# A hybrid retention and convolution block on eight cores: two row loads, the prefix steps and the conv stage's transposes are rescheduled

### What does this kernel compute?

```python
u = rmsnorm(h, norm1_w) * (1 + sc1) + sh1
q, k, v, og, cb, cc, cx, ga, gb = split(u @ w_in)
ret = head_groupnorm(retention(rotary(q), rotary(k) * d**-0.5, v))
y_ret = (silu(og) * ret) @ w_ret_out
y_conv = (cb * causal_conv3(cc * cx)) @ w_conv_out
h = h + g1 * ((sigmoid(ga) * y_ret + sigmoid(gb) * y_conv) @ w_o)
u2 = rmsnorm(h, norm2_w) * (1 + sc2) + sh2
h = h + g2 * (square(relu(u2 @ w_ff1)) @ w_ff2)
return rmsnorm(h, final_norm_w)
```

### Which lines change?

Main pairs 9 and 10 are loaded when the third prefix pair has been scaled, and no longer after the sixth and the seventh; pairs 11 and 12 are loaded at the places they had. The transposes of prefix tiles 4 to 7 all stand at step 3 (before: steps 2 and 3). `p_m` follows `p_k` by three tiles (before: four), so one call fewer stands behind the loop. The ring is opened by one buffer at steps 3, 6 and 9 (before: 4, 7 and 10). In the conv stage's first 12 groups, four calls of `m_tpart` in every four groups stand 2, 1, 1 in the second to fourth group (before: 1, 1, 2), and one of the first two evicts on VectorE.

```diff
--- before.py
+++ after.py
@@ -606,7 +606,10 @@
             kind, t = pairs[n_next[stage]]
             n_next[stage] += 1
             (x_sq, x_rs, x_sc)[stage](kind, t)
-            if stage == 2 and 6 <= n_next[2] < 10:
+            if stage == 2 and n_next[2] == 3:
+                pair_load()
+                pair_load()
+            if stage == 2 and 8 <= n_next[2] < 10:
                 pair_load()
 
         pair_load()
@@ -646,9 +649,9 @@
                 pair_do(2)
             if n_next[1] < n_next[0]:
                 pair_do(1)
-            if t >= 4:
-                p_m(t - 4, range(4), MA)
-            for kp in {2: (0, 1), 3: (2, 3), 5: (0,), 6: (1,), 7: (2, 3)}.get(t, ()):
+            if t >= 3:
+                p_m(t - 3, range(4), MA)
+            for kp in {3: (0, 1, 2, 3), 5: (0,), 6: (1,), 7: (2, 3)}.get(t, ()):
                 p_tpart(1 if t < 4 else 2, kp, 2 + kp % 2, "act")
             if g == 2:
                 p_tpart(3, i, 2, "act")
@@ -660,7 +663,7 @@
                 S.op("dve", lambda e: e.tensor_copy(out=uTh[:, :, :].rearrange("p (a b) m -> p a b m", a=2),
                                                     in_=Z[:, 6:8, :].rearrange("p a (b m) -> p a b m", b=4)[:, :, :, 510:512]),
                      reads=[uT_key(3, k) for k in R8], writes=["uTh"])
-            if t in (4, 7, 10):
+            if t in (3, 6, 9):
                 ring_open(rstate["limit"] + 1)
             if t == 10:
                 cload(kdec[:, :], kdec_d, "kdec")
@@ -689,7 +692,6 @@
         for t in range(12):
             p_m(t, [4], [2])
         norm_tail()
-        p_m(12, range(4), MA)
         m_tpart(0, 0, 1, "dve")
         for t in range(12):
             p_m(t, [5], [3])
@@ -788,11 +790,11 @@
                     n = c_groups[0]
                     c_groups[0] += 1
                     if n < 12:
-                        if n % 4 == 3:
-                            m_tpart(1 + n // 4, 2, nbank(), "act")
-                            m_tpart(1 + n // 4, 3, nbank(), "act")
-                        elif n % 4 > 0:
-                            m_tpart(1 + n // 4, n % 4 - 1, nbank(), "act")
+                        if n % 4 == 1:
+                            m_tpart(1 + n // 4, 0, nbank(), "act")
+                            m_tpart(1 + n // 4, 1, nbank(), "dve")
+                        elif n % 4 > 1:
+                            m_tpart(1 + n // 4, n % 4, nbank(), "act")
                         if n in (4, 6):
                             norm_tail()
                     elif n >= 17 and n % 2 == 1 and mod_list:
```

### What did one profiled run look like?

One profiled execution on the slowest core, in us unless ns is written; L12 is line 12 of the kernel. 1 busy time (PEld: TensorE's weight loads), 2 busy tenths in 40 slices (PEclk: granted clock), 3 DMA queues, 4 the chain that ended last, 5 costly groups with the idle time before them and its releaser, 6 DMA issues.

```text
span 1314.3 us, 19099 instructions; the slowest of 8 cores (1299.8 to 1314.3 us)
## 1 busy us (share of the span) xinstructions
PE 1227.0 (93%) x6320; PEld 581.8 (44%) x6320; DVE 506.4 (39%) x949; ACT 436.8 (33%) x738; POOL 492.9 (38%) x503
## 2 busy tenths in 40 slices
PE   2487899999999999999899999989999999999997
PEld 0243444444444455555444444444444444444443
DVE  5455455677422157776216333420000451000145
ACT  2264354221211147777531222333320113331011
POOL 1367100000000058887656222246640136663012
PEclk9789999999999999999999999999999999999999
DMA  9868900486765140000681332995454549945223
GB/s 175 215 159 169 156 6 1 64 122 80 106 79 64 24 58 1 1 2 1 108 134 17 96 112 81 212 200 87 75 86 66 112 152 173 140 65 86 51 92 125
DMA packets 86017, 123.31 MB, mean 94 GB/s; under 512 B 4640, under 2 KB 69152, under 8 KB 85920
## 3 DMA queue, kind: packets, MB, share of 16 engines
q0 software_dynamic: 67632, 70.26, 39.0%
q1 hardware_dynamic: 15984, 43.43, 10.4%
q10 hardware_dynamic: 2304, 8.39, 1.7%
HBM read 175.54 MB, written 16.78 MB: 146 GB/s over the span
## 4 chain that ended last, share of the span: by engine, by line
PE 84%; DMA 5%; DVE 3%; issue 2%; ACT 2%; POOL 2%; SPq 1%; DVEq 0%; POOLq 0%; ACTq 0%
PE PS L306 82%; DMA ring<-w_in 4%; PE PS L477 1%; DMA scr<-x_main 1%; DMA h1s<-scr 1%; ACT X L485 1%; SPq L238 1%; POOL ring L1127 0%; DVE AR L980 0%; PE PS L1018 0%; ACT Z L485 0%; DVE scr L437 0%; POOL grs L993 0%; POOL Z L1118 0%; PE PS L942 0%
## 5 line engine op out<-in xcount | busy, mean ns | idle before, releaser
L306 PE MATMUL PS<-X,ring 128*128 128x512 bf16 x2560 | 572.3, 381 | 10.6 <-ACT scr L1042 6.2
L306 PEld LDWEIGHTS PS<-X,ring 128*128 128x128 bf16 x2560 | 250.1, 98 | 311.8 <-issue 19.8
L306 PE MATMUL PS<-ring,Z 128*128 128x512 bf16 x896 | 208.2, 387 | 12.7 <-DMA ring<-w_in 7.7
L306 PEld LDWEIGHTS PS<-ring,Z 128*128 128x128 bf16 x896 | 88.3, 99 | 120.8 <-issue 23.3
L1278 DVE TENSOR_TENSOR AR<-PS,G_t 128x512 f32<-128x512 f32 x16 | 11.1, 692 | 294.9 <-PE PS L306 294.9
L1259 ACT ACTIVATE scr<-PS 128x512 f32<-128x512 f32 x128 | 76.2, 597 | 145.3 <-PE PS L306 90.1
L306 PE MATMUL PS<-Y,ring 128*128 128x512 bf16 x512 | 121.2, 382 | 0.0
L306 PE MATMUL PS<-ring,X 128*128 128x512 bf16 x512 | 117.8, 379 | 2.0 <-DVE AR L980 2.0
L306 PE MATMUL PS<-ring,Y 128*128 128x512 bf16 x512 | 113.4, 379 | 0.0
L1262 POOL TENSOR_TENSOR Z<-scr 128x512 bf16<-128x512 f32 x64 | 66.2, 1039 | 43.4 <-ACT scr L1259 38.0
L1262 POOL TENSOR_TENSOR Y<-scr 128x512 bf16<-128x512 f32 x64 | 66.6, 1041 | 36.9 <-ACT scr L1259 31.3
(11 more groups left out here) (164 smaller groups left out, 1345.0 us busy)
## 6 DMA issues: line engine op xcount, KB each, us to landing
ring<-w_ff POOLq DMA_DIRECT2D x32, 1024.0 KB, 8.5
ring<-w_in POOLq DMA_DIRECT2D x17, 1024.0 KB, 19.9
scr<-x_main SPq DMA_DIRECT2D x29, 512.0 KB, 6.1
ring<-w_ada POOLq DMA_DIRECT2D x12, 1024.0 KB, 12.1
h1s<-scr SPq DMA_DIRECT2D x16, 512.0 KB, 3.5
scr<-h1s SPq DMA_DIRECT2D x32, 256.0 KB, 4.7
y<-scr ACTq DMA_DIRECT2D x16, 512.0 KB, 4.6
scr<-x_pre SPq DMA_DIRECT2D x8, 512.0 KB, 13.8
```

Of the source, the lines that this page charges most:

```text
L306: S.op("pe", lambda e: e.matmul(out, lhsT, rhs, start=start, stop=stop), reads=list(lkeys) + list(rkeys), writes=[okey])
```

### How long did it take before?

| what | value |
|---|---|
| time, median of 3 (lowest to highest) | 1321.45 us (1319.44 to 1321.9) |
| the profiled execution's own time | 1315.84 us |
| its span on the slowest core (all cores) | 1314.3 us (1299.8 to 1314.3) |
| TensorE matmul (PE) busy | 1227.0 us, 93% |
| VectorE (DVE), ScalarE (ACT), GpSimd (POOL) busy | 506.4, 436.8, 492.9 us |
| queue of software DMA, share of 16 engines | 39.0% |
| chain that ended last, PE's share | 84% |

### What was predicted before the run?

The prediction took TensorE to set the end, so that its waits between 50 and 230 us, where removed, are time gained. Its terms, 2 + 3 + 1 + 2.5 = 8.5 us, gave 1313 us, range 1305 to 1320 us.

### Faster or slower?

Change in run time: -0.59%.

| what | before | after |
|---|---|---|
| time, median of 9 runs each | 1319.39 us | 1313.64 us |
| ratio of the times (95% interval) | 1 | 0.9941 (0.9924 to 0.9959) |
| time of the profiled execution | 1315.84 us | 1311.37 us |
| its span on the slowest core (all cores) | 1314.3 us (1299.8 to 1314.3) | 1309.7 us (1300.3 to 1309.7) |
| from the first key product to the conv stage, median of 8 cores | 99.7 us | 96.75 us |

The kernel became faster by 0.59% (0.41 to 0.76%), or 7.8 us (5.4 to 10.0). The medians are of all nine runs, while the ratio leaves out two runs after (1410.67 and 1535.15 us) in which one die's cores had a mean granted clock of 0.81 to 0.90, so the two do not give the same difference. The last two rows of the table are worked out from the timelines of PE on all eight cores; the last one runs to where the 13th group's products go on after their waits.

The account below looks back on a forecast made before the run.

Parts of the forecast that it names:

- Third term: Conv stage: of TensorE's 4.4 us waiting on ScalarE's evictions, 2.5 us goes, with two evictions, not four, before each new block.
- First term: Prefix step 2: transposes wait 5.59 us for the fourth prefix pair's scaling; filling that wait with products keeps 2 us.
- Second term: Main transpose at 132.90 us: loading pairs 9 and 10 early cuts 3 us of the 7.12 us wait behind the thirteenth pair.
- 1 us of clock: The 16 products behind the 7.12 us wait took 5.50 us on a lowered clock; a shorter wait may keep 1 us.
- The way to a slower kernel: Early main rows and earlier weights crowd prefix rows in flight; loads land some 6 us later, steps slip: about 1327 us.

### Why was the prediction right, and where it was wrong?

The forecast was 1313 us, 8.5 us less than the 1321.45 us known then; measured were 1313.64 us and a ratio of 0.9941, 7.8 us less (5.4 to 10.0). The sum came out, but not from the terms that it was made of: of 6 us forecast ahead of the conv stage about 1 us shows, and the conv stage gave nearly twice its 2.5 us. That the sum came so close is in part luck.

**The main cause is the conv stage.** With the transposes of that stage alone at their new places the kernel took 0.9953 of the time before (0.9930 to 0.9976), and with everything but that 1.0005 (0.9977 to 1.0033). Over cores whose mean granted clock stayed at 0.97 or more (undisturbed cores), the conv stage alone made a core's span 4.7 us (3.7 to 5.7) shorter, everything but that 1.3 us (0.4 to 2.3). The stage's first twelve groups, with the 13th group's waits, shortened from 76.8 to 72.4 us (medians of eight cores). With two of every four transposes done in the second group, two evictions and no longer four stand on ScalarE in front of the next block's products. This holds with all evictions on ScalarE (72.3 us); one eviction given to VectorE at the old places left 74.5 us or more, against 75.1 us in the kernel before on cores that kept their clock. So the spreading does most of it, not the engine. The timed runs of these two kernels, 0.9965 and 0.9980 of the time before, are too noisy to tell them apart.

**Third term, the conv stage: right mechanism, too small.** The prediction took 2.5 us of the 4.4 us that PE waited for ScalarE's evictions there. The waits fell by only 1.8 us, less than that, but it left out two things that a total of waits doesn't show: a product that stands alone behind a wait shows 0.38 us against 0.22 in a row, which is about 1 us for six of them, and after the long wait the granted clock fell. In the profile before, 41 products then took 10.70 us against 9.01, 1.7 us more. Together they make about 4.4 us. The last piece is not in every core: with the old places of the transposes 16 of 30 undisturbed cores in four kernels' profiles lost clock there (6 of 8 in the kernel before), with the new places 2 of 22 in three.

**First term, the wait at step 2: little kept.** The prediction kept 2 us from filling the wait for the fourth prefix pair. The key product and the row product did move into that wait, but four transposes in a row now waited for ScalarE's evictions (1.24 and 0.32 us), so the next prefix transposes (tiles 8 to 11, at 81.92 us after and 81.39 before) began only 0.5 us sooner, counted from the first key product. At the end of the loop's products PE was 1.0 us sooner on core 3 (119.02 - 51.99 = 67.03 us against 119.14 - 51.06 = 68.08 us), and gave it back: its wait for the last key product's eviction grew from between 2.0 and 2.5 us to between 2.9 and 5.4 us over the cores. The first main transposes stood at 70.2 us after the first key product in both kernels (medians of eight cores). With these steps alone the time was 1.0006 of that before (0.9978 to 1.0033); undisturbed cores were 1.0 us shorter, in an interval that holds zero. The prediction stopped at the wait that it filled and did not follow PE to the next one.

**Second term, the early main rows: its premise was wrong.** The prediction said that loading pairs 9 and 10 early takes 2 MB out of the crowded stretch and counted 3 us, and 1 us of clock. The loads were early before: the sync engine began to issue all four row tiles at 58.45 us, right behind the third prefix pair's scaling, which freed the last two of their buffers and ended at 55.83 + 1.88 = 57.71 us; its queue held nothing else between the two places in the program. The Trainium skill, in "Trainium Architecture — The Big Picture", section "Inside one NeuronCore", says that each engine has its own instruction stream and that they meet only through semaphores; this trace agrees, with the load at 58.45 us while the old place stood behind the sixth pair's scaling, which began at 78.88 us. The wait behind the thirteenth pair did shrink, from 7.12 to 2.61 us on the slowest cores and from 4.7 to 2.2 us in the median of eight; on three cores it had been only 2.1 to 2.4 us before. The 1 us of clock came and went: the 16 products behind that wait took 3.62 us and no longer 5.50, the 12 behind the grown wait ahead of it 4.72 us and no longer 2.75 (slowest cores). What shrinks the wait seems to be the weights' loads, which GpSimd issues one step earlier: with the ring alone opened earlier its median was 2.0 us, and in five profiles with the ring as before 2.6 to 5.4 us, on cores that no slow pair touched. But in that kernel the first main transposes came 1.9 us later and the last 1.3 us sooner, at a time of 1.0008 of that before (0.9971 to 1.0045). That fits contention that moved to other row pairs.

**What stays open.** What the part ahead of the conv stage is worth is known only roughly. The medians say 99.7 to 96.75 us, but kernels with that part unchanged had medians from 96.8 to 101.05 us, and single cores of one execution from 93.6 to 101.6 us. The time shows no gain (1.0005), undisturbed cores 1.3 us. Together with the 4.7 us of the conv stage this makes 6.0 us, inside the interval of the whole change's 7.8 us.

The rest can lie in pairs of neighbouring cores that ran for some 120 us at a granted clock of 0.81. Without runs that had a core below 0.97, the medians were 1317.0 us before (14 of 29 runs) and 1311.7 us with the conv stage alone (9 of 11), 5.2 us and no longer 6.2. None of the seven runs of the whole change that the ratio counts had such a core. Nothing shows that the change prevents these pairs: in the three profiles that hold one, its clock stood at 0.81 from about 95 us on, before the conv stage begins, and with the new places and all evictions on ScalarE 5 of 8 runs had a core below 0.97. For the nine runs before that the 7.8 us rest on, the cores' clocks are not on record.

The way to a slower kernel, early rows and weights that crowd rows in flight and hold up every step behind them (1327 us), showed itself in part: pair 11's rows, not waited for before, made ScalarE wait 7.12 and 2.69 us on the slowest core, and PE's wait for the eviction behind them grew from about 2 to 5.17 us. The shorter wait behind the thirteenth pair (2.61 us and no longer 7.12) made up for it.

### What carries over to other kernels?

Before a load is moved in the program, look at when its queue issued it: the sync engine's queue here ran ahead of the place where the load was written, and only what stood in front of the load in that queue, or freed its buffer, held it back. Where an engine's evictions gate the next block of products, count those that stand between the last of them and the block; spreading them earlier cost nothing here and also kept the clock that fell behind the wait on most cores. When a wait is filled with later work, follow the engine to the next thing that it must wait for before the gain is counted.

### What did the runs show of the hardware?

A short stall of PE can cost clock on top of the wait, and not in every core. After a wait of about 2 us and three of 0.29 us, with PE busy without a break before it, the granted clock of a 10 us window there was 0.83 in six of eight cores of the kernel before (a mix of the levels 2.4 and 1.2 GHz) and the 41 products behind it took 1.7 us longer; the other two cores had the same waits and kept 1.00. With the conv stage alone changed, with a wait of 2.04 us and one of 0.29 us in that place, no core lost it; with the whole change two of eight lost it and took 73.8 us for the stretch, six 72.4 us. Three other kernels with the old places lost it in 3 of 6, 4 of 8 and 3 of 8 undisturbed cores.

Two neighbouring cores can also share a slower stretch: in the kernel without the conv part, cores 2 and 3 held 0.81 in every 10 us between 95 and 135 us and again between 155 and 215 us (0.73 to 0.79 between, where PE also waited), and 41 products took 10.9 us, while cores 0 and 1 of the same die stood at 1.00 between 95 and 115 us. Two windows of core 3:

```profile
95.00:105.00 10.00, 10.00 (x58) 5.08 (x57) 5.81 (x9) 8.49 (x14) 7.84 (x9) 0.81 0.87 154
195.00:205.00 10.00, 10.00 (x51) 4.61 (x49) 5.32 (x9) 5.46 (x10) 0.00 (x0) 0.81 0.00 0
```

It went back to 1.00 with PE still busy, between 215 and 235 us, in this pair and in the pairs of two other kernels' profiles. What starts it, no run here shows; it was seen with the old and with the new places of the transposes.
